# Gated-attention scan: the per-head sums of squares as two rounded matmul passes with a remainder from GpSimd

## The edit

The sum of squares stays one f32 product in round 0. In rounds 1 to 3 ScalarE squares the output a second time into a rounded tile, GpSimd subtracts this from the f32 squares into a second rounded tile, and TensorE sums them in two passes with rounded ones. On GpSimd this subtraction stands at the head of rounds 2 and 3 and at the end; in round 1 an addition of sums of squares (`ssd_add(1)`) moves behind `ssd_weights(3)`. On ScalarE `gla_rms` and `take_values` change places, on VectorE `gla_norm` and a `z_half`, in rounds 2 and 3.

```diff
--- before.py
+++ after.py
@@ -204,6 +204,9 @@
         f_hi, f_lo = v3(yhi_t[:, spare:spare + 2 * ZC], 2), v3(ylo_t[:, spare:spare + 2 * ZC], 2)
         later = yhi_t[:, spare + 2 * ZC:spare + 2 * ZC + P]
         at_or_later = yhi_t[:, spare + 2 * ZC + P:spare + 2 * ZC + 2 * P]
+        osq_hi, osq_lo = yhi_t[:, 16 * L:16 * L + 512], ylo_t[:, 16 * L:16 * L + 512]
+        ones_r = yhi_t[:, 16 * L + 512:16 * L + 512 + P]
+        assert 16 * L + 512 + P <= YW
 
         def mask(name):
             o, n = MASKS[name]
@@ -502,16 +505,28 @@
                     ins = nc.gpsimd.tensor_tensor(qe[rows, k, e, :], em[rows], e_q[rows, k, :], ALU.mult)
                     g.sig(ins, "gla_qk") if e else g.step(ins)
 
+            def gla_squares_low(p):
+                pool.wait_ge(S("gla_sq"), p + 1)
+                pool.wait_ge(S("gla_sq_hi"), p)
+                need(pool, "gla_sums", p)
+                g.sig(nc.gpsimd.tensor_tensor(osq_lo, osq, osq_hi.bitcast(F32), ALU.subtract), "gla_sq_lo")
+
             pool.wait_ge(S("cb_taken"), 2)
             g.n.update(gla_qk=1, gla_kl=1, m_ready=4)
             for p in range(1, 4):
+                if p > 1:
+                    gla_squares_low(p - 1)
                 ssd_weights(2 * p)
                 gla_keys(p)
                 gla_products(p)
-                ssd_add(2 * p - 1)
+                if p > 1:
+                    ssd_add(2 * p - 1)
                 ssd_weights(2 * p + 1)
+                if p == 1:
+                    ssd_add(1)
                 ssd_add(2 * p)
             ssd_add(KT - 1)
+            gla_squares_low(3)
 
             add_squares(5 * KT, META)
             add_squares(6 * KT, META)
@@ -887,6 +902,9 @@
             def gla_squares(p):
                 act.wait_ge(S("gla_o"), p + 1)
                 a.sig(A(osq, bank(6), ACT.Square), "gla_sq")
+                if p:
+                    need(act, "gla_sums", p)
+                    a.sig(A(osq_hi, bank(6), ACT.Square), "gla_sq_hi")
 
             def gla_rms(p):
                 if p < 3:
@@ -903,6 +921,7 @@
                     act.wait_ge(S("gla_og"), h + 1)
                     a.sig(A(ehi[:, KT + h, :], gs[:, h % 4, :], ACT.Copy), "go_hi")
 
+            a.sig(A(ones_r, mask("ones")[:, 0:P], ACT.Copy), "ones_rounded")
             decays(0)
             take_values(0)
             feed(("ez", 0))
@@ -945,8 +964,8 @@
                     if p == 3:
                         gla_squares(2)
                     feed(("ev", p))
+                    gla_rms(p - 1)
                     take_values(p)
-                    gla_rms(p - 1)
                     feed(("ez", u))
                     half_tanh(("ez", u), zs[:, 0, :])
                     decays(u + 1)
@@ -1592,8 +1611,8 @@
                     feed(("ek", p))
                     ssd_y(u)
                     feed(("ev", p))
+                    gla_norm(p - 1)
                     z_half(("ez", u), zs[:, 0, :])
-                    gla_norm(p - 1)
                     feed(("ez", u))
                     ssd_args(u + 1)
                 z_half(("eg", u), gs[:, u % 4, :])
@@ -2183,8 +2202,15 @@
                 ins.then_inc(S("gla_o"), 1)
 
             def gla_sums(p):
-                pe.wait_ge(S("gla_sq"), p + 1)
-                mm(bank(4), ones, osq, start=True, stop=True).then_inc(S("gla_sums"), 1)
+                if p == 0:
+                    pe.wait_ge(S("gla_sq"), 1)
+                    mm(bank(4), ones, osq, start=True, stop=True).then_inc(S("gla_sums"), 1)
+                else:
+                    pe.wait_ge(S("ones_rounded"), 1)
+                    pe.wait_ge(S("gla_sq_hi"), p)
+                    mm(bank(4), ones_r, osq_hi, start=True, stop=False)
+                    pe.wait_ge(S("gla_sq_lo"), p)
+                    mm(bank(4), ones_r, osq_lo, start=False, stop=True).then_inc(S("gla_sums"), 1)
 
             pe.wait_ge(S("tkc_ready"), 1)
             for p in range(4):
```

## The computation

```python
def rms_norm_2(x, w):
    x32 = x.astype(jnp.float32)
    y = x32 * lax.rsqrt(jnp.mean(x32 * x32, axis=-1, keepdims=True) + RMS_EPS)
    return y * w.astype(jnp.float32)
...
    y_a = ssd_chunked_scan(xs, dt, a, bm, cm, d)
    y_a = rms_norm_2(y_a * jax.nn.silu(z_a), ssd_norm_w)
...
    o_b = gla_chunked(q_b, k_b, v_b, log_decay)
    o_b = rms_norm_2(o_b, gla_norm_w).reshape(bsz, L, GLA_VALUE_WIDTH) * jax.nn.silu(g_b)
    out = jnp.concatenate([y_a, o_b], axis=-1) @ w_out.astype(jnp.float32)
```

## Where the time went without the edit

| what | value |
|---|---|
| median of 3 runs | 840.57 us (840.34 to 841.18) |
| the profiled execution | 840.04 us, span 838.2 us |
| granted TensorE clock | 0.999 |
| TensorE busy | 828.9 us, 99% |
| VectorE busy | 623.1 us, 74% |
| ScalarE busy | 505.2 us, 60% |
| GpSimd busy | 124.2 us, 15% |
| stretch 540 to 680 us | holds the rounds 1 to 3 and the first output projections |
| in 620 to 640 us: TensorE, VectorE, ScalarE, GpSimd busy | 20.00, 17.52, 17.30, 8.21 us |

### One profiled run, no edit

The page is one execution under the profiler, slowest core; times in us unless marked ns, Lnnn a source line. Parts: engine busy times, 40 slices in busy tenths (PEclk is TensorE's granted clock), DMA queues, the critical chain, the costliest instruction groups (busy, mean ns, idle before and its releaser), DMA issues.

```text
span 838.2 us, 16865 instructions
## 1 busy us (share of the span) xinstructions
PE 828.9 (99%) x6768; PEld 799.4 (95%) x6768; DVE 623.1 (74%) x1055; ACT 505.2 (60%) x877; POOL 124.2 (15%) x119
## 2 busy tenths in 40 slices
PE   9999999999999999999999999999999999999997
PEld 8999999999999999999999999999999999888896
DVE  6657888886666689777664478999889696568765
ACT  7447566555444576555554368787978554356755
POOL 1000000000000305433441100043515010000002
PEclk9999999999999999999999999999999999999999
DMA  9754334445555536655665535645555376654331
GB/s 320 264 159 143 134 114 164 127 146 180 178 184 192 170 101 202 206 178 184 194 193 187 195 90 164 193 139 181 162 162 175 102 231 187 187 173 129 127 101 51
DMA packets 39854, 139.81 MB, mean 167 GB/s; under 512 B 4433, under 2 KB 5089, under 8 KB 39649
## 3 DMA queue, kind: packets, MB, share of 16 engines
q1 hardware_dynamic: 38160, 135.90, 50.9%
q10 hardware_dynamic: 1616, 2.84, 1.1%
HBM read 137.65 MB, written 1.06 MB: 165 GB/s over the span
## 4 chain that ended last, share of the span: by engine, by line
PE 88%; DVE 6%; ACT 3%; issue 1%; POOL 1%; DMA 0%; DVEq 0%; SPq 0%; ACTq 0%; POOLq 0%
PE ps L1806 66%; PE ps L1871 4%; PE ps L1809 4%; PE ps L1830 4%; DVE weights_lo L1076 2%; PE ps L2006 1%; PE ps L1991 1%; PE ps L2020 1%; PE ps L2275 1%; PE ps L2293 1%; DVE arena L1386 1%; PE ps L1927 1%; ACT weights_hi L543 1%; PE ps L2283 1%; PE ps L2135 1%
## 5 line engine op out<-in xcount | busy, mean ns | idle before, releaser
L1076 DVE TENSOR_TENSOR weights_lo<-raw_weights,weights_hi 128x1024 fp32r<-128x1024 f32 x251 | 312.3, 1248 | 83.2 <-ACT weights_hi L543 82.0
L543 ACT ACTIVATE weights_hi<-raw_weights 128x1024 fp32r<-128x1024 f32 x250 | 262.2, 1053 | 145.5 <-PE ps L1806 61.1
L1806 PE MATMUL ps<-x_hi,weights_hi 128*128 128x256 f32 (+3 forms) x1184 | 341.8, 289 | 0.3 <-DVE weights_lo L1076 0.2
L1806 PE MATMUL ps<-x_lo,weights_hi 128*128 128x256 f32 (+3 forms) x1184 | 333.7, 282 | 0.0
L1806 PE MATMUL ps<-x_hi,weights_lo 128*128 128x256 f32 (+3 forms) x1184 | 333.0, 281 | 0.0
L1806 PEld LDWEIGHTS ps<-x_hi,weights_hi 128*128 128x128 f32 x1184 | 222.8, 188 | 6.8 <-issue 5.6
L1806 PEld LDWEIGHTS ps<-x_lo,weights_hi 128*128 128x128 f32 x1184 | 222.9, 188 | 0.6 <-issue 0.4
L1806 PEld LDWEIGHTS ps<-x_hi,weights_lo 128*128 128x128 f32 x1184 | 223.2, 189 | 0.0
L1806 PE MATMUL ps<-y_hi,weights_hi 128*128 128x256 f32 (+1 forms) x488 | 137.7, 282 | 0.0
L1806 PE MATMUL ps<-y_lo,weights_hi 128*128 128x256 f32 (+1 forms) x488 | 137.4, 282 | 0.0
L1806 PE MATMUL ps<-y_hi,weights_lo 128*128 128x256 f32 (+1 forms) x488 | 137.1, 281 | 0.0
(11 more groups left out here) (280 smaller groups left out, 1185.9 us busy)
## 6 DMA issues: line engine op xcount, KB each, us to landing
raw_weights<-weights_in SPq DMA_DIRECT2D x251, 512.0 KB, 4.0
arena<-decay_rows ACTq DMA_DIRECT2D x8, 256.0 KB, 4.0
masks<-masks_in SPq DMA_DIRECT2D x1, 1186.0 KB, 8.4
raw_weights<-weights_in SPq DMA_DIRECT2D x4, 256.0 KB, 4.4
hidden<-xT_in SPq DMA_DIRECT2D x3, 272.0 KB, 5.0
hidden<-xT_in SPq DMA_DIRECT2D x1, 276.0 KB, 3.1
gate_w<-gate_w_in ACTq DMA_DIRECT2D x1, 256.0 KB, 3.7
out<-arena ACTq DMA_DIRECT2D x1, 256.0 KB, 2.1
```

The source lines that it names most:

```text
L543: a.sig(A(whi[:, s * CW:(s + 1) * CW], raw[:, (c % RAW) * CW:(c % RAW + 1) * CW], ACT.Copy), "hi_ready")
L1076: d.sig(TT(wlo[:, s * CW:(s + 1) * CW], raw[:, (c % RAW) * CW:(c % RAW + 1) * CW], whi[:, s * CW:(s + 1) * CW].bitcast(F32), ALU.subtract) ...
L1806: ins = mm(bank(BANK_OF[no])[:, 0:b - a], wt, x_[:, kt, a:b], start=s0, stop=s1)
```

## A guess before measuring

TensorE, at full clock and almost never idle, was taken as the bound. From 840.57 us, 1.8 saved, 1.3 and 0.4 added were said to give 840.4; the forecast was 840.3 us, range 838.8 to 842.0.

## On the chip

Change in run time: +0.73%.

The kernel after takes 846.64 us (median of 5 runs, 846.36 to 846.66) against 840.34 us (839.91 to 841.18) before: 6.3 us slower, ratio 1.0073 with a 95% interval of 1.0062 to 1.0083.

What follows compares the result with a forecast made beforehand.

Steps and rivals of the forecast that it cites:

- a wait of the sum: Round 3: TensorE waits for GpSimd's remainder before the sum's second pass, 0.3 to 2.0 us, taken as 1.3.
- a delay late in the round: Round 3: the remainder pushes back GpSimd's keys and products, which may hold up the last pair of heads, 0.4 us.
- In the other two rounds there is time enough: Outside round 3, the remainder on GpSimd was to cause no wait; no cost was charged.
- The 0.66 us of waits that the moved addition was to take off: Round 1: TensorE's waits of 0.45 and 0.21 us for GpSimd's products ahead of two heads, mostly removed.
- The added squares and the later eviction of values fall into slack: The second squares and later taking of values were to cost nothing.
- A rounded pass of 512 columns: On TensorE in the sums of squares: about 0.24 us a pass, 0.47 for two.
- a sum saves: Two rounded passes instead of one f32 sum on TensorE: 0.39 us saved in each of three rounds.
- The second square ends: Round 3, squares of round 2: the first starts at 629.06 us, the second ends near 630.1.
- some 1.5: Round 3: GpSimd's 128x512 remainder takes up to 3.2 us, or some 1.5 if VectorE leaves it alone.
- 1.2 us of gain: Shorter sums on TensorE over three rounds, 0.39 us each, were to save 1.2 us.

Runs made afterwards that it cites:

- the kernel with both orders right: The kernel after with GpSimd's remainder behind the first pair of products of rounds 2 and 3 and round 1's additions in their old order: 843.34 us, ratio 1.0035.

## Afterwards

### Why the prediction was wrong

**The main cause, missed.** The change puts a subtraction on GpSimd, the remainder of the squares, at the head of rounds 2 and 3, and this costs most of the 6.3 us: with the moved addition put back the kernel took 845.88 us with the remainder and 840.85 without it (the sums then read the high part twice), 5.0 us less. The prediction asked when the remainder's inputs are ready, how long it takes and which product needs it, and charged a wait of the sum and a delay late in the round, 1.7 us together. It did not ask what stands right behind it; this step failed. There stand the decayed weights of the round's first pair of heads, which need nothing of it: before they started at 616.74 us, 13 us ahead of TensorE's need at 630.19. An engine takes its list in the order of the program, so GpSimd idled 18.25 us for the squares, the products started at 633.48 us, and TensorE waited 3.39 us for them. With only the sums freed from the remainder, and all else left, the time stayed at 847.19 us; with only the remainder put behind those products it fell from 846.64 to 843.68 us.

**The rest of the remainder, priced too low.** Behind those products, and with the addition put back, the remainder still costs 2.5 us (843.34 us against 840.85 without it), where 1.7 were foreseen. TensorE waited 1.41 us for it in round 3 (1.3 predicted, out of 0.3 to 2.0) and 0.36 and 1.01 us for the last pair's products (0.4 predicted). "In the other two rounds there is time enough" failed in round 2 of that kernel: TensorE waited 0.87 us for VectorE's remainder of the weights, which took 2.34 us beside GpSimd's subtraction and 1.22 without it.

**The 0.66 us of waits that the moved addition was to take off.** They did go, and TensorE was even 1.48 us ahead at the end of round 1, as the matmuls of the two heads now ran interleaved. But the gain could not be kept: the next thing that TensorE needed came from VectorE, which was not earlier but 0.67 us later, since GpSimd's products now ran beside its products of plain tiles (2.32 us for two instead of 0.76). TensorE waited 1.39 us, its granted clock fell to half for over 3 us, and the lead of 1.48 became a lag of 1.89. The move alone, in the kernel before, made 840.99 us of 840.30: part of the lag is gained back in round 2.

**What follows a wait, left out.** The prediction priced a wait of TensorE at its length. With the wait of 3.39 us TensorE's lag behind the kernel before grew by 3.46 us (from 0.97 to 4.43), and by its next turn of values, behind the sum of squares, by another 2.18 us, though the sum between them is shorter by 0.40 us at full clock: 2.6 us. About 1.0 of them come from the way in which the products arrived, one head's after the other's: the eight matmuls then take 1.84 us at full clock, a wait of 0.21 us between the heads included (571.67 to 573.51 in the kernel before), where they take 0.81 when all is ready (630.19 to 631.00 before). The remaining 1.6 us, worked out from these starts, are the low clock's; the windows show 0.50 in 636 to 638 us and 0.72 after it. The levels seen are the 1.2 and the 2.4 GHz of "TensorE: Matmul & The Clock Gate", section The HAM clock gate, in the Trainium skill.

**Too lightly passed over.** "The added squares and the later eviction of values fall into slack" failed for the squares in round 3. ScalarE has no gap there, and the exponentials behind the second square release GpSimd's last products, which before came just in time. With no remainder at all (the sums reading the high part twice, the addition put back) the kernel was no faster than before (840.85 against 840.34 us, ratio 1.0006, 0.9996 to 1.0015), although each of three sums is 0.40 us shorter: a wait of 1.21 us in round 3 took the gain.

**Right.** A rounded pass of 512 columns takes 0.23 us (0.24 predicted) and a sum saves 0.40 us (0.39). The second square ends at 631.37 us, 0.3 us later than foreseen (630.1) once the 0.97 us by which TensorE was late are taken off (about 1 us later in the kernel with both orders right). The remainder takes 1.28 to 2.03 us over all kernels, where "some 1.5" to 3.2 us was stated.

The 6.3 us in steps, each the difference of two medians: 0.5 us for the second square and the exchanges, less what the shorter sums save (its interval holds no change at all; 1.2 us of gain were predicted); 2.5 us for the remainder even in the better place (1.7 predicted); 2.5 us for its place ahead of the first products (not seen); 0.8 us for the moved addition (0.66 of gain predicted). The sizes depend on the order in which the steps are taken: with the remainder already behind the products the moved addition costs 0.3 us, and with the addition moved the place costs 3.0. The prediction's own terms add up to 840.5 us, not 840.4, which changes nothing.

What remains open is how the first step divides: no kernel undid the exchanges of `gla_rms` and `take_values` and of `gla_norm` and `z_half` alone. Nor was the low clock at the very end explained (0.74 over the last 8.2 us after, 0.92 before, worth about 0.4 us by the starts).

### What to carry to other kernels

Before work is put on an engine with a short busy time, read its list, not its share: GpSimd was 15% busy, and what counted was which operation stood right behind the new one, and when its reader wants it. Put an operation that waits for late data behind all that is ready earlier. And where the bottleneck engine is served just in time, a small lead is worth nothing unless the next supplier is earlier too. Price a wait at more than its length: here one of 1.39 us cost 1.5 us more at the low clock (TensorE's lag grew from 0.35 to 1.89 us behind it), and one of 3.39 us cost 1.6 us more.

### What the runs showed of the hardware

- The clock can fall after quite short waits of TensorE, and equal waits don't cost the same: with the remainder moved behind the first products alone, it fell to 0.50 behind a wait of 1.42 us for the remainder; with the addition also put back, behind one of 1.41 us and with the same products around it, it stayed at 1.00. Windows of the latter (stretch and its length; busy time of TensorE, its weight loads, VectorE, ScalarE and GpSimd; then the granted clock, the DMA share and GB/s):

```profile
632.00:634.00 2.00, 0.59 (x2) 0.27 (x3) 2.00 (x3) 1.98 (x3) 1.83 (x2) 1.00 0.77 244
634.00:636.00 2.00, 2.00 (x17) 1.96 (x18) 2.00 (x2) 1.96 (x3) 1.92 (x2) 1.00 0.73 219
636.00:638.00 2.00, 2.00 (x20) 2.00 (x19) 1.97 (x4) 1.83 (x4) 1.92 (x2) 1.00 0.89 272
```

- GpSimd and VectorE slow each other: two products of VectorE took 2.35 us beside GpSimd's instead of 0.76, and in the kernel after one 128x256 operation of GpSimd took 1.61 us beside VectorE's work on the weights in round 2, and 0.72 us in round 3, where VectorE stood idle:

```profile
599.40 1.61 POOL L499 TENSOR_TENSOR arena<-arena 128x256 f32<-128x256 f32 x1
...
636.58 0.72 POOL L499 TENSOR_TENSOR arena<-arena 128x256 f32<-128x256 f32 x1
```

- The small matmuls of two heads, each on 64 columns of the array (128*64 in the rows), run interleaved when the inputs of both are ready: eight took 0.81 us together and 1.84 us one head after the other (with a wait of 0.21 us between the heads), both at full clock.
